# Eight of block 1's modulation blocks as TensorE row products ahead of the delta rule's solve

## The edit

The eight blocks of block 1 leave the late list, which keeps 24: two for each merge step and one for each output step. Their weights are loaded by SyncE in quarters (two row tiles each, 0.5 MB) into the Z projection's ring slot once the Z products are done. TensorE multiplies them with the conditioning vector as the stationary side, broadcast to 32 columns; the eight row tiles go in turn to four groups of 32 output partitions. ScalarE copies the bank to SBUF, and four products with a vector that is 1 at partitions 0, 32, 64 and 96 give the sums as columns. All of it stands in TensorE's order between the Z projection and `solve_pe`, and in ScalarE's between the Z projection and `solve_act`.

```diff
-ADA_LATE = N_ADA - ADA_FIRST + LAYERS * N_ADA
+ADA_MID = N_ADA - ADA_FIRST
+ADA_LATE = LAYERS * N_ADA
...
+            pool.memset(QUADS[:, :], 0.0).then_inc(pack_zero, 1)
+            pool.wait_ge(pack_zero, 2)
+            for q in range(4):
+                pool.memset(QUADS[32 * q:32 * q + 1, :], 1.0).then_inc(pack_zero, 1)
+                pool.wait_ge(pack_zero, 3 + q)
...
+            pe.wait_ge(ada_acc, b + 1 if b < ADA_FIRST else b + 1 - ADA_MID)
...
         def ada_late_pool(pool):
             pool.wait_ge(gd_intra, 8)
             for i in range(ADA_LATE):
-                b = ADA_FIRST + i
                 if i >= 2:
-                    pool.wait_ge(ada_acc, b - 1)
-                layer, j = divmod(b - N_ADA, N_ADA)
-                src = rows(a["ada_w"][0], 512 * b, 512) if b < N_ADA else rows(a["w_ada_2"][layer], 512 * j, 512)
+                    pool.wait_ge(ada_acc, ADA_FIRST + i - 1)
+                layer, j = divmod(i, N_ADA)
+                src = rows(a["w_ada_2"][layer], 512 * j, 512)
                 pool.dma_start(AB[:, i % 2, :].rearrange("p (k n) -> p k n", n=512), src).then_inc(ada_in[i % 2], 16)
 
 
         def late_blocks(c, out):
-            return [24 + c] if out else [3 * c, 3 * c + 1, 3 * c + 2]
+            return [16 + c] if out else [2 * c, 2 * c + 1]
 
         def ada_late_dve(dve, own, c, out):
+            n = 4 * ADA_FIRST
+            if not out and c == 0:
+                dve.wait_ge(ada_row, ADA_MID + 1)
+                own(dve.tensor_tensor(MOD[:, n:NMOD], MOD[:, n:NMOD], VEC[:, 0, V_ADAB + n:V_ADAB + NMOD], ALU.add))
+                gain_dve(dve, own, 1, VEC[:, 0, V_GFFN:V_GFFN + KC])
+                dve.sem_inc(mod_ready, 1)
             for i in late_blocks(c, out):
-                b = ADA_FIRST + i
                 dve.wait_ge(cact_ready, 2)
                 dve.wait_ge(ada_in[i % 2], 16 * (i // 2 + 1))
-                ada_block_dve(dve, own, b, AB[:, i % 2, :].rearrange("p (k n) -> p k n", n=512), CACT[:, int(b >= N_ADA), :])
-            n = 4 * ADA_FIRST
-            if not out and c == 4:
-                dve.wait_ge(ada_sum, N_ADA)
-                own(dve.tensor_tensor(MOD[:, n:NMOD], PS[5][:, n:NMOD], VEC[:, 0, V_ADAB + n:V_ADAB + NMOD], ALU.add))
-                gain_dve(dve, own, 1, VEC[:, 0, V_GFFN:V_GFFN + KC])
-                dve.sem_inc(mod_ready, 1)
+                ada_block_dve(dve, own, N_ADA + i, AB[:, i % 2, :].rearrange("p (k n) -> p k n", n=512), CACT[:, 1, :])
             if out and c == KC - 1:
-                dve.wait_ge(ada_sum, ADA_FIRST + ADA_LATE)
+                dve.wait_ge(ada_sum, N_ADA + ADA_LATE)
                 own(dve.tensor_tensor(MODL[:, :, :].rearrange("p l m -> p (l m)"), PS[7][:, 0:LAYERS * NMOD],
                                       VEC[:, 2, 0:LAYERS * NMOD], ALU.add))
 
         def ada_late_pe(pe, c, out):
             for i in late_blocks(c, out):
-                ada_block_pe(pe, ADA_FIRST + i)
-
+                ada_block_pe(pe, N_ADA + i)
+
+
+        QUARTERS = 4
+        MID_AT = B1 + 19
+        MID = W[MID_AT % RING].rearrange("p (q k n) -> p q k n", q=QUARTERS, n=512)
+
+        def mid_load(sp):
+
+            sp.wait_ge(proj_done, 36)
+            for i in range(ADA_MID):
+                w = rows(a["ada_w"][0], 512 * (ADA_FIRST + i), 512)
+                for q in range(QUARTERS):
+                    if i >= 1:
+                        sp.wait_ge(ada_part, QUARTERS * (i - 1) + q + 1)
+                    sp.dma_start(MID[:, q, :, :], w[:, 2 * q:2 * q + 2, :]).then_inc(y_gathered[q], 16)
+
+        def mid_pe(pe):
+
+            def columns(i):
+                pe.wait_ge(ada_row, i + 1)
+                for j in range(4):
+                    mm = pe.matmul(PS[7][:, 4 * i + j:4 * i + j + 1], TMP[:, i % 2, j * P:(j + 1) * P], QUADS[:, :], start=True, stop=True)
+                mm.then_inc(ada_sum, 1)
+
+            pe.wait_ge(gd_lower, len(UNITS))
+            for i in range(ADA_MID):
+                if i >= 2:
+                    pe.wait_ge(ada_row, i - 1)
+                for q in range(QUARTERS):
+                    pe.wait_ge(y_gathered[q], 16 * (i + 1))
+                    for k in (2 * q, 2 * q + 1):
+                        g = k % 4
+                        mm = pe.matmul(PS[4 + i % 2][32 * g:32 * g + 32, :], CACT[:, 0, k:k + 1].to_broadcast([P, 32]), MID[:, q, k % 2, :],
+                                       start=(k < 4), stop=(k >= 4))
+                    mm.then_inc(ada_part, 1)
+                if i >= 1:
+                    columns(i - 1)
+            columns(ADA_MID - 1)
+
+        def mid_act(act):
+            for i in range(ADA_MID):
+                act.wait_ge(ada_part, QUARTERS * (i + 1))
+                if i >= 2:
+                    act.wait_ge(ada_sum, ADA_FIRST + i - 1)
+                act.activation(TMP[:, i % 2, :], PS[4 + i % 2][:, :], ACT.Copy).then_inc(ada_row, 1)
+            act.wait_ge(ada_sum, N_ADA)
+            act.activation(MOD[:, 4 * ADA_FIRST:NMOD], PS[7][:, 0:4 * ADA_MID], ACT.Copy).then_inc(ada_row, 1)
...
                 group(pe, 32 + t, None, token_products(slot(B1 + 19), t, HN))
             pe.wait_ge(proj_taken, 36)
+            mid_pe(pe)
             solve_pe(pe)
             recur_pe(pe)
...
                 act.activation(Z[:, t, :], take(act, 32 + t, None)[:, :], ACT.Silu).then_inc(proj_taken, 1)
+            mid_act(act)
             solve_act(act)
             recur_act(act)
...
-                dve.wait_ge(y_gathered[t], 16)
+                dve.wait_ge(y_gathered[t], 16 * ADA_MID + 16)
...
                 load(sp, n, None, block1_parts(n), block1_after(n - RING) if n >= RING else None)
+                if n == MID_AT:
+                    mid_load(sp)
```

More of the change, by code:

```diff
@@ L132, in build @@
         EPSC = sb("EPSC", [P, 4])
+        QUADS = sb("QUADS", [P, 1])
         GW = sb("GW", [P, KC, 64])
@@ L179, in build @@
         ada_in = [sem(f"ada_in{j}") for j in range(2)]
+        ada_part, ada_row = sem("ada_part"), sem("ada_row")
         sq_ready, ss_done, rstd_ready, hn_ready = sem("sq_ready"), sem("ss_done"), sem("rstd_ready"), sem("hn_ready")
@@ L333, in ada_block_pe @@
         def ada_block_pe(pe, b):
-            pe.wait_ge(ada_acc, b + 1)
+            pe.wait_ge(ada_acc, b + 1 if b < ADA_FIRST else b + 1 - ADA_MID)
             bank, c0 = (5, 4 * b) if b < N_ADA else (7, 4 * (b - N_ADA))
```

## What the kernel has to compute

```python
def first_block(x, c, ada_w, ...):              # block 1, once
    c_act = jax.nn.silu(c)
    mod = c_act @ ada_w[l] + ada_b[l]
    sh1, sc1, gt1, sh2, sc2, gt2 = jnp.split(mod, 6, axis=-1)
    hn = rmsnorm(h_res, norm_mix_g[l]) * (1.0 + sc1) + sh1
    h_res = h_res + gt1 * hybrid_mixer(hn, ...)  # mLSTM, gated delta rule, merge, w_out
    hn = rmsnorm(h_res, norm_ffn_g[l]) * (1.0 + sc2) + sh2
    h_res = h_res + gt2 * hierarchical_moe(hn, ...)

def second_block(x, c, ..., w_ada, b_ada, ...):  # two layers, each with its own w_ada
    mod = silu(c) @ w_ada[l] + b_ada[l]
    ...
```

## Baseline

| | |
|---|---|
| median of 3 runs | 3193.81 us |
| the profiled execution's own time | 3190.04 us |
| its span | 3188.4 us |
| mean granted TensorE clock | 0.935 |
| TensorE busy | 2830.3 us, 89% |
| VectorE busy | 1386.9 us, 43% |
| ScalarE busy | 628.4 us, 20% |
| GpSimd busy | 611.6 us, 19% |
| DMA, mean | 115 GB/s |
| chain that ended last | PE 78%, issue 7%, DVE 6%, DMA 5%, ACT 2% |

### One profiled run, no edit

The page is one execution under the profiler, slowest core; times in us unless marked ns, Lnnn a source line. Parts: engine busy times, 40 slices in busy tenths (PEclk is TensorE's granted clock), DMA queues, the critical chain, the costliest instruction groups (busy, mean ns, idle before and its releaser), DMA issues.

```text
span 3188.4 us, 31478 instructions
## 1 busy us (share of the span) xinstructions
PE 2830.3 (89%) x11947; PEld 1715.8 (54%) x11947; DVE 1386.9 (43%) x2047; ACT 628.4 (20%) x1229; POOL 611.6 (19%) x482
## 2 busy tenths in 40 slices
PE   4999863876986899779999989999999999899988
PEld 3444441733444333234554458888644554488877
DVE  4345549476665111132311157872223212387741
ACT  2132240310002111123223022210122221221200
POOL 1000002410010233300000144543200001254432
PEclk7999976987996999979999989999999999899999
DMA  6110000078583999702111212322212011132221
GB/s 235 53 53 27 1 1 0 19 274 316 193 311 140 388 368 374 296 26 79 53 53 53 79 53 80 100 80 73 72 61 72 27 67 65 53 99 87 63 73 63
DMA packets 165032, 365.11 MB, mean 115 GB/s; under 512 B 15948, under 2 KB 86122, under 8 KB 151270
## 3 DMA queue, kind: packets, MB, share of 16 engines
q1 hardware_dynamic: 130112, 268.45, 23.4%
q0 software_dynamic: 33152, 89.19, 7.6%
q10 hardware_dynamic: 1613, 5.39, 0.4%
HBM read 403.49 MB, written 16.78 MB: 132 GB/s over the span
## 4 chain that ended last, share of the span: by engine, by line
PE 78%; issue 7%; DVE 6%; DMA 5%; ACT 2%; POOL 1%; SPq 0%; ACTq 0%; POOLq 0%; DVEq 0%
PE PSALL L438 32%; PE PSALL L2381 24%; PE PSALL L1630 5%; PE PSALL L1653 2%; DMA W<-in_w_branch_b 2%; PE PSALL L1939 1%; PE PSALL L1105 1%; PE PSALL L714 1%; PE PSALL L408 1%; PE PSALL L733 1%; PE PSALL L338 1%; PE PSALL L452 1%; DMA AR<-in_w_up 1%; PE PSALL L1619 1%; DVE TMP L417 1%
## 5 line engine op out<-in xcount | busy, mean ns | idle before, releaser
L438 PE MATMUL PSALL<-HN,W 128*128 128x512 f32 x1440 | 659.1, 609 | 40.2 <-DMA W<-in_w_branch_b 31.9
L438 PEld LDWEIGHTS PSALL<-HN,W 128*128 128x128 f32 x1440 | 273.0, 195 | 380.7 <-issue 362.8
L438 PE MATMUL PSALL<-AR,W 128*128 128x512 f32 x752 | 333.9, 601 | 10.0 <-issue 5.1
L2381 PE MATMUL PSALL<-AR,W 128*128 128x256 f32 x1408 | 320.9, 380 | 0.0
L2381 PEld LDWEIGHTS PSALL<-AR,W 128*128 128x128 f32 x1408 | 268.3, 191 | 35.6
L438 PEld LDWEIGHTS PSALL<-AR,W 128*128 128x128 f32 x752 | 144.0, 193 | 189.4 <-issue 184.6
L2331 POOL TENSOR_TENSOR HBT<-W 128x512 f32<-128x512 f32 x22 | 28.6, 1302 | 985.4 <-DMA W<-in_w_up 858.3
L2381 PE MATMUL PSALL<-HN,W 128*128 128x256 f32 x704 | 171.8, 386 | 23.5 <-DVE HN L420 23.5
L2381 PEld LDWEIGHTS PSALL<-HN,W 128*128 128x128 f32 x704 | 134.9, 193 | 46.5 <-DVE HN L420 29.1
L438 PE MATMUL PSALL<-W,HN 128*128 128x512 f32 x320 | 142.3, 603 | 4.4 <-DVE W L1063 4.4
L2506 DVE TENSOR_SCALAR AR<-AR,VEC 128x512 f32<-128x512 f32 x88 | 119.9, 1363 | 1.6
(11 more groups left out here) (534 smaller groups left out, 3836.6 us busy)
## 6 DMA issues: line engine op xcount, KB each, us to landing
W<-in_w_up SPq DMA_DIRECT2D x60, 1024.0 KB, 13.3
W<-in_w_in SPq DMA_DIRECT2D x26, 2048.0 KB
AR<-in_w_ada POOLq DMA_DIRECT2D x24, 2048.0 KB, 8.5
W<-in_w_down SPq DMA_DIRECT2D x16, 1408.0 KB, 8.0
AR<-in_ada_w POOLq DMA_DIRECT2D x8, 2048.0 KB, 8.7
W<-in_w_gate SPq DMA_DIRECT2D x16, 1024.0 KB, 10.4
W<-in_w_down SPq DMA_DIRECT2D x16, 1024.0 KB, 11.9
AR<-in_w_gate SPq DMA_DIRECT2D x16, 1024.0 KB, 8.9
```

What stands on the lines that cost most here:

```text
L438: mm = pe.matmul(o, l, r, start=(i == 0), stop=(i == len(products) - 1))
L2381: mm = pe.matmul(o, w[:, j, :], moving[:, j, :], start=(fresh and j == 0), stop=(j == n - 1), skip_group_check=True)
```

## On the chip

Change in run time: -0.23%.

| | before | after |
|---|---|---|
| median of 20 runs | 3191.26 us | 3184.4 us |
| lowest to highest | 3181.98 to 3201.76 | 3173.14 to 3194.84 |
| ratio, 95% interval | | 0.9977 (0.9966 to 0.9988) |
| span of the profiled execution | 3188.4 us | 3183.0 us |

The change takes 6.9 us off the medians, about 0.2%, and by the interval 4 to 11 us. The runs of one kernel spread over some 20 us, so the cause is read from the lengths of stages in the profiled executions and not from totals alone.

The account below looks back on a forecast made before the run. It took loads to pace the row products, and VectorE not to limit the merge. Terms +3 (late solve) − 2 (clock) − 6.9 (sums) − 5 (wait) − 2 (output weights) = −13 us, from 3194 to 3181 us, range 3170 to 3193.

Parts of the forecast that it names:

- Column sums, −6.9 us: In the merge, one block of column sums in three leaves TensorE's path in each of eight steps: 6.9 us less.
- Shared DMA traffic in the second half's wait, −5 us: Wait of 26.36 us before the merge's second half: about one block (2.1 MB) less there ends it some 5 us sooner.
- The solve late by 3 us, paced by the loads: Row products before the solve: quarters reloaded only after use lower the load rate, so the solve begins about 3 us late.
- 373 reckoned with as the best case: Row products' loads: at the merge's busiest rate, 373 GB/s, 16.8 MB take 45 us; a lower rate was expected.
- The way to a slower kernel that the forecast named: Row products: low clock, no column-group overlap, 55 us; solve 12 us late, 3199 us in all; slower had chance 0.11.
- A warm clock, −2 us: First solve pass, 11.21 us where the next took 8.90: a warm clock should give back about 2 us.
- Output weights, −2 us: Output stage: less shared DMA traffic brings its weights perhaps 2 us sooner; its one block per step and stall stay.

## Review

### Why the prediction was right in its direction and its range, and where its terms missed

The forecast was 13 us less, to 3181 us from 3194; measured were 6.9 us less (4 to 11 by the interval), to 3184.4 from 3191.3. The main cause is in the merge stage, which from its first product to the output stage took 210.7 us in place of 227.6, 16.9 us less. Three things make it: fewer bytes share the DMA engines with the merge's second weights (7.7 us), a third of the late blocks' column sums has left TensorE's path (5.3 us), and the granted clock no longer falls behind those sums (3.4 us). Another 1.1 us less ahead of the output stage and 0.6 us more behind the two waits make up the 16.9. Part is given back ahead of the merge: the solve starts 4.5 us late and the merge's first weights come 2.7 us late. That the total came out within the forecast range is in part luck, as several terms missed, and in both directions.

- *Column sums, −6.9 us.* The mechanism was right, the sum was not: it counted all eight steps of the merge, but the sums of the fourth run in the wait for weights, and those of the eighth while TensorE waits for the output stage. On the path are six steps, 6 × (2.57 − 1.68) = 5.3 us. What the forecast did not have made up for it: in the kernel before, the granted clock fell to half behind the sums of two steps, which then took 22.4 us in place of 20.7; in the kernel after it fell behind none. With three quarters of those sums left out of the old kernel, each half of the merge was 3.7 to 3.9 us shorter, 2.0 by the sums and 1.7 by the clock. Why the shorter sums keep the clock up was not tried.
- *Shared DMA traffic in the second half's wait, −5 us.* The mechanism was right, the size small: the wait fell by 7.7 us (31.3 to 23.6). It was reckoned with one block of 2.1 MB less; the profiles show 11.9 and 9.1 MB moved in the two waits. These bytes are the wait times its rate and so no proof of the cause; the proof is a run. Thinning six late loads of the later layers, with all column sums and all of VectorE's work left in the old kernel, brought the wait to 22.3 us. Giving VectorE nearly a third less to do, with all loads left in, left it at 32.5 us. Over all kernels the wait was 28.6 to 32.5 us with the full loads (three profiles) and 22.3 to 23.6 with fewer (five). So the relief of VectorE, the engine that the blocks were taken from, is worth nothing there in itself. The Trainium skill ("Trainium Kernel Development and Optimization", Key Constraints) says that transfers issued from different engines' queues run on the same 16 DMA engines and interleave. The runs agree: with fewer bytes in loads that GpSimd issues, a wait for loads that SyncE issues fell from 31.3 to 22.3 us.
- *The solve late by 3 us, paced by the loads.* Right in kind: 4.5 us. The row products' quarters took 5.2 us from issue to landing at the median, and the stretch moved 300 GB/s, not the 373 reckoned with as the best case. With one block of weights loaded instead of eight the solve came at VectorE's end again, 52.5 us after the Z products. The way to a slower kernel that the forecast named, products without overlap at the low clock, did not occur: the clock was at 1.00 from 520 us on, and eight products took 1.92 us where eight projections of that width take 3.4. The Trainium skill ("TensorEngine Tiling (Array Packing)", Key Properties) says that tiles of the array operate independently and can run products in parallel. The trace agrees as far as it goes, about 1.8-fold for four groups of 32 columns; how long such a product takes alone was not tried.
- *A warm clock, −2 us.* This term failed: the first solve pass fell from 11.21 to 10.57 us, 0.6 us, and the solve and the recurrence together kept their 78.3 us. The size of the term was right, since the low clock cost that pass 2.3 us before. But the pass did not run warm: the row products had brought the granted clock to 1.00 (2.4 GHz), it fell to 0.50 (1.2 GHz) as the pass began, behind 1.9 us of column sums, and cost 1.7 us again.
- *Output weights, −2 us.* From the merge's end to the output stage 1.1 us was gained, and 0.9 in that stage.
- *Not in the sum: the merge's first weights.* That wait grew by 2.7 us, to 31.5. It is reproducible: 31.3 to 32.0 us in the three kernels with the change, 28.7 to 28.8 in the five without. It does not come from the number of the row products' loads, since it was 31.3 us with one block of weights and 32.0 with six. Most of it lies in the issue: from SyncE's first load of the stage to its last passed 6.0 to 6.5 us with the change and 4.0 to 4.3 without. The rest goes with the rate, as in the middle of the wait the DMA engines moved 386 to 388 GB/s where they had moved 413 to 415. The first two late blocks now come from another weight array than before, but later in the kernel before that array was read at 399 to 421 GB/s (749 to 755 us). The reason stays open.

The terms as read from the stages sum to −10.5 us from the Z products' end to the second norm. That lies within the interval of the totals; the distance to −6.9 is not explained further, as the profiled executions differ by 8 us before any changed stage and the same code took 501.0 to 513.5 us there in five of them.

### What to carry to other kernels

When work leaves an engine, price separately what it takes along: its bytes, its steps in other engines' order, and its own time; here only the first two were worth anything. Count a step only where it lies on the chain: two of the eight column sums ran inside waits and were free. And look at the granted clock behind such small products: a projection step lost 1.7 us or more each time it fell there. Fill another engine's idle stretch only with what the stretch can feed: 16.8 MB in 52 us needs more than the 300 GB/s that a single buffer reloaded by quarters reached. And in a kernel whose later stages depend on data, an experiment may change only values that such a stage does not see.

### What the runs showed of the hardware that was not expected

TensorE's granted clock can fall in the middle of unbroken work: in the kernel before it went from 1.00 (2.4 GHz) to 0.51 (1.2 GHz) right behind 2.57 us of one-column products (733 us), and in the kernel after from 1.00 to 0.50 at the start of the solve, behind 1.9 us of them (there TensorE had waited for loads in between, up to 564 us). It came back while the wider products behind ran on. Behind the shorter sums of the merge, 1.68 or 1.90 us, it stayed up in all 24 cases.

The expert stage's length changed with what its router reads: with altered modulation it took 303.8 to 325.7 us, with the true one 316.4 to 318.6. In the kernel before, its chain has waits of 17 to 21 us for expert weights, three in all; the kernel with fewer bytes in block 1's blocks had one left, of 15.8 us. A difference in what is routed where thus moved that stage by up to 14.8 us, more than the change under study moved the total.
